# Prompt attention over two query heads at a time, and both branch projections in three rounded terms

## What was changed

Prompt attention is cut into 36 units over two query heads and two key/value heads, four pieces in the four score banks. The compressed branch is one unit for all four query tiles. Masks are written into the bank first, and the scores are added to them. Weighing takes both heads of a pair in one product of 256 columns, and the compressed part opens the accumulation of each tile. In the branch stage the mLSTM and attention projections become three rounded terms as the gate projections are; the remainders lie in place of the operands, the transposes of the convolution state come after the first gate unit, and a chunk's weights are loaded as soon as the ones before in its slot are cut.

```diff
 
 
+def rounded_view(nc, name, shape):
+
+    n = 4
+    for size in shape[1:]:
+        n *= size
+    return nc.alloc_sbuf_tensor_at(name, shape, F32R, offset=nc.sbuf_base - n)
...
-        UNITS = [(r, p, i, br) for r in range(R) for p in range(2) for i in range(PT_) for br in range(3)]
+        sem = lambda name: s.semaphore("a_" + name)
+        UNITS = [(br, p, pair, i) for p in range(2) for pair in range(2)
+                 for br, i in [(0, None)] + [(br, i) for i in range(PT_) for br in (1, 2)]]
         N = len(UNITS)
-        SCALE, TURN, WEIGH = 3, 4, 6
-        DEEP, FULL = 6, 3 * PT_
+        PIECES, HELD = 4, 3
+        CW = PT_ * PCMP
+        TURN, WEIGH = 2, 3
         causal = sb("causal_add", [P, P], BF16)
-        cmp_add = sb("cmp_add", [P, PT_, PCMP], BF16)
+        cmp_add = sb("cmp_add", [P, CW], BF16)
         eye = sb("identity_bf16", [P, P], BF16)
-        prob = sb("prob", [P, 2 * DEEP, SEQ])
-        pT = sb("prob_turned", [P, 6, SEQ])
-        nmax = sb("minus_max", [P, 16])
-        sums = sb("sums", [P, 4, 2, 3])
-        alpha = sb("alpha", [P, 2, 2, 3])
-        in_, masks, scored, maxed, exped, scaled, turned, moved, weighed, step, copied = [sem(n) for n in (
-            "a_masks_in", "a_masks_ready", "a_scored", "a_maxed", "a_exped", "a_scaled", "a_turned", "a_moved", "a_weighed",
-            "a_step", "a_copied")]
+        prob = sb("prob", [P, HELD, PIECES, SEQ])
+        pT = sb("prob_turned", [P, 2, 2, PT_, 2 * P])
+        pcT = s.kv[0:PCMP, :, 0:512]
+        nmax = sb("minus_max", [P, 2, PIECES, PT_])
+        sums = sb("sums", [P, HELD, PIECES, PT_])
+        alpha = sb("alpha", [P, 2, PIECES, PT_])
+        in_, masks, scored, maxed, c_read, exped, c_exped, scaled, turned, moved, weighed, step, copied = [sem(n) for n in (
+            "masks_in", "masks_ready", "scored", "maxed", "cmp_read", "exped", "cmp_exped", "scaled", "turned",
+            "moved", "weighed", "step", "copied")]
         block = ctx.enter_context(nc.Block())
-        S_BANK = lambda n, o: 2 * (n % 2) + o
-        T_BANK = lambda o: 4 + o
-        O_BANK = lambda n: 6 + n // FULL % 2
+        S_BANK = lambda piece: piece
+        T_BANK = lambda q: 4 + q % 2
+        compressed = lambda n: UNITS[n][0] == 0
+        O_USE = lambda n: 2 * (2 * UNITS[n][1] + UNITS[n][2]) + UNITS[n][3] // 2
+        O_BANK = lambda n: 6 + O_USE(n) % 2
+        cmp_before = lambda n: sum(compressed(m) for m in range(n))
+        whole_before = lambda n: n - cmp_before(n)
 
         def keys(n):
-            r, p, i, br = UNITS[n]
-            return PCMP if br == 0 else P * (i + 1)
-
-        def blocks(n):
-
-            r, p, i, br = UNITS[n]
-            return [(0, PCMP)] if br == 0 else [(j, P) for j in range(i + 1)]
-
-        def held(n, o):
-
-            return prob[:, 2 * (n % DEEP) + o, :]
+            return P * (UNITS[n][3] + 1)
+
+        def chunks(n):
+
+            if compressed(n):
+                return [[(piece, i) for i in range(PT_)] for piece in range(PIECES)]
+            i = UNITS[n][3]
+            if i == 0:
+                return [[(2 * r + o, 0) for o in range(2) for r in range(2)]]
+            return [[(2 * r + o, j) for j in range(j0, min(j0 + 2, i + 1)) for r in range(2)]
+                    for j0 in range(0, i + 1, 2) for o in range(2)]
+
+        chunks_before = lambda n: sum(len(chunks(m)) for m in range(n))
+
+        def held(n, piece):
+            return prob[:, n % HELD, piece, 0:CW if compressed(n) else keys(n)]
...
         @block.tensor
         def _(pe):
@@ -1721,42 +1745,56 @@
 
             def score(n):
 
-                r, p, i, br = UNITS[n]
-                if n >= 2:
-                    pe.wait_ge(exped, 2 * n - 2)
-                for o in range(2):
-                    h = slice(AD * o, AD * (o + 1))
-                    rhs = s.kc_p[h, p, :] if br == 0 else s.kT[h, br - 1, p, 0:keys(n)]
-                    pe.matmul(s.ps[:, S_BANK(n, o), 0:keys(n)], s.qT[h, p, r, cols(i)], rhs, start=True, stop=False)
-                for o in range(2):
-                    bank = s.ps[:, S_BANK(n, o), :]
-                    out, mask = (bank[:, 0:PCMP], cmp_add[:, i, :]) if br == 0 else (bank[:, keys(n) - P:keys(n)], causal[:])
-                    pe.matmul(out, eye[:], mask, start=False, stop=True).then_inc(scored, 1)
+                br, p, pair, i = UNITS[n]
+                if n > 0:
+                    pe.wait_ge(*((c_read, PIECES * cmp_before(n)) if compressed(n - 1) else (exped, PIECES * whole_before(n))))
+                for piece in range(PIECES):
+                    bank = s.ps[:, S_BANK(piece), :]
+                    out, mask = (bank[:, 0:CW], cmp_add[:]) if br == 0 else (bank[:, keys(n) - P:keys(n)], causal[:])
+                    pe.matmul(out, eye[:], mask, start=True, stop=False, skip_group_check=True)
+                for r in range(2):
+                    tiles = range(PT_) if br == 0 else (i,)
+                    for t in tiles:
+                        for o in range(2):
+                            h = slice(AD * o, AD * (o + 1))
+                            out, rhs = (slice(PCMP * t, PCMP * (t + 1)), s.kc_p[h, p, :]) if br == 0 else \
+                                (slice(0, keys(n)), s.kT[h, br - 1, p, 0:keys(n)])
+                            last = pe.matmul(s.ps[:, S_BANK(2 * r + o), out], s.qT[h, p, 2 * pair + r, cols(t)], rhs, start=False, stop=True,
+                                             skip_group_check=True)
+                            if t == tiles[-1]:
+                                last.then_inc(scored, 1)
 
             def turn(n):
 
-                for o in range(2):
-                    pe.wait_ge(scaled, 2 * n + o + 1)
-                    if n >= 1:
-                        pe.wait_ge(moved, 2 * n + o - 1)
-                    for j, w in blocks(n):
-                        last = pe.transpose(s.ps[0:w, T_BANK(o), P * j:P * (j + 1)], held(n, o)[:, P * j:P * j + w], s.ident[:])
+                pe.wait_ge(scaled, n + 1)
+                width = PCMP if compressed(n) else P
+                for c, tiles in enumerate(chunks(n)):
+                    q = chunks_before(n) + c
+                    if q >= 2:
+                        pe.wait_ge(moved, q - 1)
+                    for at, (piece, j) in enumerate(tiles):
+                        last = pe.transpose(s.ps[0:width, T_BANK(q), P * at:P * (at + 1)], held(n, piece)[:, width * j:width * (j + 1)], s.ident[:])
                     last.then_inc(turned, 1)
 
             def weigh(n):
 
-                r, p, i, br = UNITS[n]
-                pe.wait_ge(moved, 2 * n + 2)
-                if n % FULL == 0 and n >= 2 * FULL:
-                    pe.wait_ge(copied, n // FULL - 1)
-                for j, w in blocks(n):
+                br, p, pair, i = UNITS[n]
+                if br == 0:
+                    return
+                pe.wait_ge(moved, chunks_before(n + 1))
+                if br == 1 and i % 2 == 0 and O_USE(n) >= 2:
+                    pe.wait_ge(copied, O_USE(n) - 1)
+                at = 2 * P * (i % 2)
+                out = lambda o: s.ps[AD * o:AD * (o + 1), O_BANK(n), at:at + 2 * P]
+                if br == 1:
                     for o in range(2):
                         g = 2 * p + o
-                        v = s.vc_p[:, AD * g:AD * (g + 1)] if br == 0 else \
-                            s.kv[:, j, 512 * br + 256 + AD * g:512 * br + 256 + AD * (g + 1)]
-                        last = pe.matmul(s.ps[AD * o:AD * (o + 1), O_BANK(n), cols(i)], v,
-                                         pT[0:w, 2 * (n % 3) + o, P * j:P * (j + 1)],
-                                         start=br == 0, stop=br == 2 and j == i)
+                        pe.matmul(out(o).rearrange("d (r q) -> d r q", r=2), s.vc_p[:, AD * g:AD * (g + 1)], pcT[:, o::2, cols(i)],
+                                  start=True, stop=False)
+                for j in range(i + 1):
+                    for o in range(2):
+                        v = 512 * br + 256 + AD * (2 * p + o)
+                        last = pe.matmul(out(o), s.kv[:, j, v:v + AD], pT[:, n % 2, o, j, :], start=False, stop=br == 2 and j == i)
                 last.then_inc(weighed, 1)
 
             for n in range(N + WEIGH):
@@ -1772,23 +1810,41 @@
 
             def exponent(n):
 
-                for o in range(2):
-                    u = 2 * n + o
-                    act.wait_ge(maxed, u + 1)
-                    if n >= DEEP:
-                        act.wait_ge(turned, u - 2 * DEEP + 1)
-                    act.activation(held(n, o)[:, 0:keys(n)], s.ps[:, S_BANK(n, o), 0:keys(n)], ACT.Exp,
-                                   bias=nmax[:, u % 16:u % 16 + 1],
-                                   accum_out=sums[:, n // 3 % 4, o, n % 3:n % 3 + 1]).then_inc(exped, 1)
+                if n >= HELD:
+                    act.wait_ge(turned, chunks_before(n - HELD + 1))
+                if compressed(n):
```

(212 more changed lines are left out.)

28 lines of the change are left out of this document (16 added, 12 removed).

## The program it belongs to

```python
def masked_softmax(s, mask):
    s = jnp.where(mask, s, -jnp.inf)
    m = jnp.max(s, axis=-1, keepdims=True)
    m = jnp.where(jnp.isfinite(m), m, 0.0)
    e = jnp.exp(s - m)
    return e / jnp.maximum(jnp.sum(e, axis=-1, keepdims=True), jnp.finfo(jnp.float32).tiny)

# nsa_block, for each block of queries; SEQ = 512, so the 8 blocks of keys are all selected
p_c = masked_softmax(jnp.einsum('bqgrd,bjgd->bgrqj', qg, cmp_kv[:, :, 0]), cmp_end[None, :] <= qpos[:, None])
o_c = jnp.einsum('bgrqj,bjgd->bqgrd', p_c, cmp_kv[:, :, 1])      # 31 compressed keys
...
o_s = jnp.einsum('bgrqkl,bgqkld->bqgrd', p_s, sel[..., 1, :])
...
o_w = jnp.einsum('bgrqw,bwgd->bqgrd', p_w, win_kv[:, :, 1])
o = g[..., 0:1] * o_c + g[..., 1:2] * o_s + g[..., 2:3] * o_w

# decoder_layer: D_MODEL = 1024
mixed = jax.nn.sigmoid(ga) * (hm @ w_branch_m) + jax.nn.sigmoid(gb) * (ha @ w_branch_a)
```

## Where the time went without the edit

| | |
|---|---|
| time, median of 3 runs | 2052.96 us (2043.22 to 2054.05) |
| profiled execution | 2060.7 us, span 2059.1 us |
| TensorE (PE) busy | 1902.1 us, 92% |
| VectorE (DVE) busy | 829.1 us, 40% |
| ScalarE (ACT) busy | 655.5 us, 32% |
| prompt attention | 704.8 us (first load of its masks) to about 921 us |
| branch stage | 1317 us to about 1535 us |

### One profiled run, no edit

One profiled execution on the slowest core, in us unless ns is written; L12 is line 12 of the kernel. 1 busy time (PEld: TensorE's weight loads), 2 busy tenths in 40 slices (PEclk: granted clock), 3 DMA queues, 4 the chain that ended last, 5 costly groups with the idle time before them and its releaser, 6 DMA issues. The chain is left out here.

```text
span 2059.1 us, 35624 instructions
## 1 busy us (share of the span) xinstructions
PE 1902.1 (92%) x13139; PEld 1413.2 (69%) x13139; DVE 829.1 (40%) x1916; ACT 655.5 (32%) x1448; POOL 104.2 (5%) x250
## 2 busy tenths in 40 slices
PE   5999978897999899989999999799999599998998
PEld 3776445453345655557778887699986599998776
DVE  2000335454322266663444444311116554544555
ACT  2011100032001266763444444311104345554332
POOL 0000000000000000002111210000000011211000
PEclk8999989998998599999999999799999699999999
DMA  8544110374611110005666663222224032233222
GB/s 293 178 164 165 41 47 11 114 263 166 212 63 44 40 52 2 1 16 192 209 204 198 217 209 117 77 82 83 72 72 138 23 101 81 81 92 92 85 82 82
DMA packets 190450, 229.65 MB, mean 112 GB/s; under 512 B 22679, under 2 KB 143452, under 8 KB 190051
## 3 DMA queue, kind: packets, MB, share of 16 engines
q1 hardware_dynamic: 181390, 198.92, 29.9%
q0 software_dynamic: 8960, 29.37, 4.5%
HBM read 212.72 MB, written 23.85 MB: 115 GB/s over the span
## 5 line engine op out<-in xcount | busy, mean ns | idle before, releaser
L218 PE MATMUL ps<-h_high,up_split_weights 128*128 128x272 f32 x1408 | 235.9, 290 | 6.5 <-DVE h_low L206 6.5
L218 PEld LDWEIGHTS ps<-h_high,up_split_weights 128*128 128x128 f32 x1408 | 199.8, 190 | 6.6 <-issue 6.6
L277 PE MATMUL ps<-weights,h_fm 128*128 128x512 f32 x320 | 142.0, 605 | 4.9 <-DMA weights<-in_w_in 3.1
L218 PE MATMUL ps<-h_low,up_split_weights 128*128 128x272 f32 x704 | 146.0, 289 | 0.0
L1542 PEld LDWEIGHTS ps<-dc_segments_fm,cmp_w_sb 64*128 64x128 f32 x2048 | 122.5, 187 | 30.3 <-issue 24.5
L1542 PE MATMUL ps<-dc_segments_fm,cmp_w_sb 64*128 64x128 f32 x2048 | 139.5, 280 | 0.1
L2453 PE MATMUL ps<-ffn_out_split_weights,ffn_out_split_lhs 128*128 128x512 f32 x528 | 127.9, 401 | 1.5 <-DVE ffn_out_split_lhs L2520 1.5
L642 PE MATMUL ps<-h_fm,weights 128*128 128x272 f32 x512 | 124.1, 402 | 1.7 <-ACTq L699 1.7
L2453 PEld LDWEIGHTS ps<-ffn_out_split_weights,ffn_out_split_lhs 128*128 128x128 f32 x528 | 99.9, 191 | 35.3 <-issue 9.2
L277 PEld LDWEIGHTS ps<-weights,h_fm 128*128 128x128 f32 x320 | 61.6, 194 | 84.7 <-issue 80.7
L1662 POOL DMA_DIRECT2D weights<-in_cache_cmp_kv x112 | 60.2, 538 | 1169.9 <-issue 1169.9
(11 more groups left out here) (475 smaller groups left out, 3074.9 us busy)
## 6 DMA issues: line engine op xcount, KB each, us to landing
slc_pages<-in_cache_slc_kv SPq DMA_DIRECT2D x256, 128.0 KB, 2.2
weights<-in_cache_cmp_kv POOLq DMA_DIRECT2D x112, 256.0 KB, 3.8
weights<-in_w_in SPq DMA_DIRECT2D x13, 2048.0 KB, 8.3
weights<-in_w_up SPq DMA_DIRECT2D x44, 512.0 KB, 4.6
ada_rest_weights<-in_w_ada SPq DMA_DIRECT2D x16, 1024.0 KB, 7.4
mlstm_fm_then_residual<-in_state_C SPq DMA_DIRECT2D x8, 1024.0 KB, 6.1
out_s_C<-c_new SPq DMA_DIRECT2D x8, 1024.0 KB, 8.4
win_rows<-in_cache_win_kv SPq DMA_DIRECT2D x16, 512.0 KB, 3.6
```

Of the source, the lines that this page charges most:

```text
L218: last = pe.matmul(out(half), a[:, k, c0:c0 + P], b[:, k, half * HALF:(half + 1) * HALF], start=k == 0 and n == 0, stop=k == KT - 1 and n ...
L277: last = pe.matmul(ps[0:rows(t), (at + t) % 5, 0:width], lhs[:, k, cols(t)], w[:, k, c0:c0 + width], start=k == 0, stop=k == ktiles - 1)
```

## On the chip

Faster: a run takes 1.6% less time than it did.

The kernel after takes 2020.36 us (median of 4 runs, 2017.18 to 2028.81), against 2053.51 us for the kernel before (4 runs, 2043.22 to 2055.4): a ratio of 0.9836, 95% interval 0.9807 to 0.9864. That is 33 us faster, inside the stated range and above the stated time. The profiled executions lie 39 us apart (spans 2059.1 and 2020.2 us); that of the kernel before was longer than each of its four timed runs.

A forecast was written before the change was run, and what follows sets the result against it. TensorE was taken to set the pace where the change acts. From 2053 us, 20 us off for the branch stage and 27 us net for prompt attention gave 2006 us, range 1978 to 2032 us.

The forecast's parts named there:

- the part on attention: Prompt attention: merging and smaller savings, less waits for score banks, net about 27 us off a stage of 214 us.
- The branch projections: Branch stage: three rounded terms take 6.0 us per unit, saving about 1.25 us in each of sixteen float32 units, 20 us.
- The casts and remainders: Branch stage: added ScalarE and VectorE work hides under 12 us of products; conv-state transposes cost about what the earlier start gives.
- The merged compressed unit: Prompt attention, compressed branch: halved weighing products and masks cut from 64 to 16 leave 25 of 48.8 us, 24 saved.
- The other units, over two heads: Prompt attention: a few us more saved from fewer small exponents, accumulator reads and handovers; same columns, half the weighing weight loads.
- the loss from one set of score banks: Prompt attention: next unit's scores wait for all four exponents; small units bound by VectorE and ScalarE, near 3 us each.
- The strongest way to the other side: Prompt attention: TensorE waits about 2 us in each of 32 whole units, costing 75 us, ending near 2080; slower: 0.03.
- Fewer weight loads in weighing: Prompt attention: remaining products keep the same columns, with half the weight loads in weighing; no separate size given.

## Looking back

### Why the prediction held, and which of its terms did not

The time lies inside the range, and the direction is right, but 47 us were forecast and 33 measured: 20 forecast and 20.6 measured in the branch stage, 27 forecast and 15.6 measured in the stage of prompt attention. (The prediction took that stage for 214 us long; it was 217.8.) The time fell inside a range that was 54 us wide because its larger measured part was right; the part on attention was not, and 3 us of the 15.6 that it did give are clock and stage ends, which were not in the sum. That they fell on the side of the forecast is luck.

**The branch projections: right.** The forecast was 6.0 us instead of about 7.25 us for each of 16 units, 20 us in all, with the casts hidden. The stage fell by 20.6 us, and the kernel with this part alone was 18.6 us faster (ratio 0.990). The pace of a k tile, 0.75 us for six products of 272 columns, carried over unchanged from the gate projections. This is the larger of the two causes of the outcome. In the trace, 32 float32 products of 272 columns in 14.5 us are 453 ns each, while one rounded term of the same columns took 125 ns, so that three terms come to 375 ns. "FP8 and Floating Point Precision" of the Trainium skill, under "TensorE Precision Notes", says that a true float32 product goes through the array in four passes. The trace agrees in size: a quarter of 453 ns is 113 ns, near the 125 ns of one rounded term.

**The casts and remainders: right.** VectorE has 29 us more and ScalarE 23 us more to do in the branch stage, and TensorE's idle time in it is 6.8 us, against 6.6 before. The transposes of the convolution state, set behind the first gate unit, let the first product start 5.0 us after the stage begins instead of 9.6. They take 2.9 us there, and behind them the granted clock falls to half for a short stretch once more: nothing that shows beside the rest.

**The merged compressed unit: the right cause, mis-sized.** The forecast was 24 us saved from one unit for four query tiles, 25 us left out of 48.8 us of TensorE. With the compressed branch left out of each kernel, a pair of heads at full clock took 39.8 us in both, instead of 50.2 us before and 47.0 us after the change. So over four pairs the branch cost 42 us before and 29 us merged: 13 us saved, and this merging is the cause of the gain in attention. (With the attention alone changed the kernel was 11.5 us faster, 95% interval 4 to 14.) The term was off at both ends: the branch held the stage for 42 us and not for 48.8, which is a sum of busy times of groups that overlap and stood in part at half clock, and 29 us of it were left and not 25. (The whole stages lie 50.2 and 25.3 us apart, which looks like the forecast. But TensorE ran for 33 us of the stage before at half clock and for 13 us without compressed units, and for 19 and 29 us after the change, and by an estimate from the price of a stretch at half clock this makes up the other half.)

**The other units, over two heads: nothing gained, and longer ends.** The forecast counted a few us saved by fewer small instructions and half the weight loads, and left the loss from one set of score banks at nothing in the sum. This is the step of the prediction that failed most plainly. Without compressed units the new order of selected and window units had less for TensorE to do but the same 39.8 us for a pair at full clock, the new one by an estimate that takes off 1.0 us for a stretch at half clock. Their stages took 176.8 us in the new order and 167.6 us in the old one: of these 9.2 us, some 3 are clock, and some 6 a longer opening and end of the stage, as the last two units are twice as large as before and drain alone (20.7 us from the last mask to the end of the stage, 12.1 before). In the kernels as they are, TensorE's work for a pair at full clock fell from 47.6 to 40.3 us, 29 us over four pairs, about what was forecast; its idle time rose from 2.6 to 6.8 us, 17 us over four pairs. The masks that open a unit wait for the exponents of all four banks: 14.8 us in the stage, where that wait was 0.4.

**The strongest way to the other side was the right mechanism at the wrong size.** It had TensorE wait some 2 us in each whole unit, 75 us in all. There were 12 waits for exponents, and the longest was 1.5 us. That the wait for four banks costs little by itself was shown by releasing them head by head: the wait fell from 14.8 to 2.8 us, a pair of heads at full clock took 46.4 us instead of 47.0, and the kernel 2017.9 us instead of 2020.4, which is inside the noise. The products were then cut into shorter runs (masks of two banks, scores of two, masks again), 2.11 us for a unit of 384 keys instead of 1.82. "TensorEngine Tiling (Array Packing)" of the Trainium skill says under "Key Properties" that a change of the tiling mode drains TensorE. Scores contract over 64 rows and masks over 128; if these are two modes, the two pieces of timeline are as this would have it, but no run here sets the mode apart from the shorter runs.

**Fewer weight loads in weighing: worth nothing.** With 128 of the weighing products cut in two again the kernel took 2021.7 us, 1.4 more, and a pair of heads with one short stretch at half clock 48.3 us instead of 48.0.

**What stays open.** Row maxima of selected and window units left out shortened a pair of heads at full clock from 47.0 to 42.8 us after the change and from 50.2 to 47.1 us before it, 17 and 12 us over four pairs. VectorE's link is thus part of the pace of both orders and a larger part of the new one's; whether by its length or by VectorE's freed time was not separated. Nor was the share of the wait for exponents and of that for the turned probabilities (10.2 us after, 9.3 before) in the new idle time. Why some executions have more short stretches at half clock than others is not shown: the same attention code had one such stretch behind its opening in one execution and three in another.

### What to carry to other kernels

Merging units pays where each instruction is small: 64 compressed scores of 31 keys with their own masks, exponents and moves cost 42 us at full clock, four merged units 29 us. Where the pieces were already 128 to 512 columns wide, the larger unit with one set of buffers took the same time for a pair of heads, 39.8 us, and only made the tail longer. Price the two kinds apart, by leaving each out, before adding their gains, and compare periods of the same granted clock; whole stages overstated the gain of merging here by a factor of two, 25 us for 13. And don't read a fall of busy time as a fall of time, as 35 us of busy time gave 16 us here.

### What the runs showed of the hardware

Busy and idle time of TensorE are not two separate costs. At full clock, the same work for a pair of heads was 40.3 us busy and 6.8 idle with four masks and four scores in a row, and 43.0 us busy and 3.4 idle with two masks and two scores in turn, in 47.0 and 46.4 us.

The price of half clock depends on how much idle time an order has. A short stretch at half clock made a period 1.4 to 1.5 us longer in the old order, where one head takes 25.1 us at full clock with 23.8 us of TensorE, and 1.0 us longer in the new one, which takes 47.0 us with 40.3.

The unchanged part ahead of attention varies between executions, and the clock goes with it. It has the same 2,811 TensorE records in every trace, and attention began at 694.8 us where TensorE ran for 105 us of that part at half clock, at 701.0 us with 121 us, at 704.8 us with 130 and at 705.8 us with 134. Whole runs of the kernel before reached from 2040.4 us, at a mean granted clock of 0.947, to 2060.5 us at 0.936. A difference of 5 or 10 us between two profiled spans can come from there, so stages were compared by their own bounds; but a stage has such stretches too, and only periods of the same clock are free of it.
